# Sample attention of a hybrid decoder layer: gate products between score rounds, 8 KB page runs, and output rows scaled one group later

### What does this kernel compute?

```python
def fox_sample(q, k_new, v_new, lf_new, pool_k, pool_v, pool_lf, page_table):
    kp = pool_k[page_table].reshape(DB, -1, H, hd)      # 8 pages of 128 rows per sequence
    vp = pool_v[page_table].reshape(DB, -1, H, hd)
    ...
    s = jnp.einsum('bqhd,bkhd->bhqk', q, k_all).astype(jnp.float32) * SCALE
    s = s + c[:, :, P:, None] - c[:, :, None, :]        # forget bias
    s = jnp.where(mask, s, -jnp.inf)
    p = jax.nn.softmax(s, axis=-1)
    return jnp.einsum('bhqk,bkhd->bqhd', p.astype(v_all.dtype), v_all)

def dsw_sample(q, k_new, v_new, buf_k, buf_v):          # dilated windows over 1024 state rows
    ...
    out = dilated_attend(q, kb, vb, idx, valid)
    return out, kb[:, -L:], vb[:, -L:]

def merge_ffn(x, of, od, ga, gb, w_o_fox, w_o_dsw, w_out, norm2_g, w_gate, w_up, w_down):
    m = (jax.nn.sigmoid(ga) * (of.reshape(B, T, FOX_W) @ w_o_fox)
         + jax.nn.sigmoid(gb) * (od.reshape(B, T, DSW_W) @ w_o_dsw))
    h = x + m @ w_out
    u = rmsnorm(h, norm2_g)
    return h + (jax.nn.silu(u @ w_gate) * (u @ w_up)) @ w_down
```

### What was edited?

- Fox pages are loaded as 32 runs of 8 KB (four rows to a partition, every fourth partition for a page), four pages to one semaphore; the far window rows of a group are one transfer of 128 runs of 8 KB. Biases and window counts are laid in the same new order of rows.
- In the scores of groups 1 to 7, four gate products are laid between each two rounds. Those of the fox scores are the 12 that followed them; those of the window scores are taken from the 36 that followed.
- The output rows of group b are scaled by VectorE between the fourth and the fifth key transpose of group b+2, transposed by TensorE between the two score products of group b+2, and copied by ScalarE at the head of that step. They were scaled after the maxima of group b+1, right behind the outputs of group b.
- Some buffers move (first queries, keys and values of group 0). All values of group 0 are now loaded ahead but for the new rows and the windows; two far blocks of keys of group 1 are not loaded ahead any more. GpSimd loads the bias rows after the spread queries are moved (`qr_moved`).

```diff
+        def quad(rows_, s, a):
+            return rows_[a::4, s:s + 4, :].rearrange("p s n -> p (s n)")
...
-            def key(b, ch, page):
-                src = page_of(ck_v, page[ch]) if ch < NPG else window(sk_v, b, ch - NPG)
-                sp.dma_start(key_rows(b, ch), src).then_inc(k_in[ch], 16)
...
             def page_of(a, r):
-                return a[ds(r, 1)].rearrange("a g n -> (a g) n")
+                return a[ds(r, 1)].rearrange("a (i j) n -> (a i) (j n)", j=4)
...
+            def far(a, b):
+                return a[b, 512:1024].rearrange("(p j) n -> p (j n)", j=4)
...
+            def fox_keys(b, h, page):
+                for a in range(4):
+                    sp.dma_start(quad(GF, 4 * h, a), page_of(ck_v, page[4 * h + a])).then_inc(k_in[h], 16)
+
+            def dsw_keys(b):
+                dst = D0 if b == 0 else GD
+                sp.dma_start(dst[:, 0], near(sk_v, b)).then_inc(k_in[2], 16)
+                sp.dma_start(flat(dst[:, 1:NDW]), far(sk_v, b)).then_inc(k_in[3], 16)
+
+            def fox_values(b, h, page):
+                for a in range(4):
+                    sp.dma_start(value_quad(b, h, a), page_of(cv_v, page[4 * h + a])).then_inc(values_in(b, 0), 16)
...
                 if b >= 0 and b < DB - 2:
-                    for ch in range(NALL):
-                        if ch in (0, NPG):
-                            sp.wait_ge(sc_ps, 2 * (b + 1) + 1 + ch // NPG)
-                        key(b + 2, ch, following)
+                    sp.wait_ge(sc_ps, 2 * b + 3)
+                    for h in range(2):
+                        fox_keys(b + 2, h, following)
+                    sp.wait_ge(sc_ps, 2 * b + 4)
+                    dsw_keys(b + 2)
...
             pool.wait_ge(ncs_st, 32)
+            pool.wait_ge(qr_moved, 4)
             pool.dma_start(dswb, dsw_rows).then_inc(ln_in, 16)
...
             for b in range(DB - 1):
                 early, late, rest = ends_in(b)
+                if b:
+                    outT(b - 1)
                 halves_done(early)
...
                 probs_T(b + 1, 1)
-                outT(b)
                 probs_T(b + 1, 2)
...
             def keysT(b, ch):
...
+                part = ch // 4 if ch < NPG else 2 if ch == NPG else 3
+                dve.wait_ge(k_in[part], (64 if part < 2 else 16) * (b + 1))
                 V.transpose(key_rows(b, ch), key_rows(b, ch)).then_inc(kt_ok, 1)
...
             for b in range(DB - 1):
                 early, late, rest = ends_in(b)
-                for ch in range(NPG):
+                for ch in range(4):
+                    keysT(b + 1, ch)
+                if b:
+                    out_rows(b - 1)
+                for ch in range(4, NPG):
                     keysT(b + 1, ch)
...
                 softmax_max(b + 1)
-                out_rows(b)
                 splits_of(early + late)
+            out_rows(DB - 2)
...
                 for e in range(4):
+                    if e:
+                        fill(between // 3)
                     for c in range(NPAIR):
...
             for b in range(DB - 1):
-                scores(b + 1, 0)
-                fill(FILLS[0])
-                scores(b + 1, 1)
-                fill(FILLS[1])
+                scores(b + 1, 0, FILLS[0])
+                if b:
+                    out_rows_T(b - 1)
+                scores(b + 1, 1, FILLS[0])
+                fill(FILLS[1] - FILLS[0])
                 outputs(b)
                 probs_T(b + 1, 0)
                 fill(FILLS[2])
                 probs_T(b + 1, 1)
-                out_rows_T(b)
                 fill(FILLS[3])
```

More of the change, by code:

```diff
@@ L169, in program @@
         PTs = put([2, 2, TP], Z + 30976)
-        Q0 = put([2, 2, NPAIR * 2, DB, DS], Z + 11184)
-        D0 = put([NDW + 1, W], Z + 12208)
-        V0 = put([3, W], Z + 15360)
+        Q0 = put([2, 2, NPAIR * 2, DB, DS], SEL)
+        D0 = put([NDW + 1, W], Z + 11184)
+        V0 = put([4, W], Z + 14256)
         WR = put([4, 1024], Z)
@@ L209, in value_rows @@
         def value_rows(b, k, ch):
-            if b == 0 and k == 0 and 4 <= ch < 7:
+            if b == 0 and k == 0 and ch >= 4:
                 return V0[:, ch - 4, :]
@@ L215, in value_rows, with value_quad @@
             return key_rows(b, ch + k * NPG)
+        def quad(rows_, s, a):
+            return rows_[a::4, s:s + 4, :].rearrange("p s n -> p (s n)")
+        def value_quad(b, h, a):
+            if b == 0 and h == 1:
+                return quad(V0, 0, a)
+            return quad(Vf if b < DB - 1 else GF, 4 * h, a)
         def value_new(b, k):
@@ L308, in program @@
         lt_ps, lp_ok = sem("logf_pages_T_psum"), sem("logf_page_sums")
-        k0_in = sem("first_keys_in")
-        k_in = [sem(f"keys_in{s}") for s in range(NALL)]
+        k_in = [sem("keys_in_" + s) for s in ("fox_low", "fox_high", "near", "far")]
         x_moved = sem("x_stored_and_back")
@@ L386, in page_of, with near, flat @@
             def page_of(a, r):
-                return a[ds(r, 1)].rearrange("a g n -> (a g) n")
[L389 to L392, removed]
-            def key(b, ch, page):
-                src = page_of(ck_v, page[ch]) if ch < NPG else window(sk_v, b, ch - NPG)
-                sp.dma_start(key_rows(b, ch), src).then_inc(k_in[ch], 16)
-            def fox_values(b, page, n0, n1):
-                for n in range(n0, n1):
-                    sp.dma_start(value_rows(b, 0, n), page_of(cv_v, page[n])).then_inc(values_in(b, 0), 16)
+                return a[ds(r, 1)].rearrange("a (i j) n -> (a i) (j n)", j=4)
+            def near(a, b):
+                return a[b, 0:512].rearrange("(g r) n -> g r n", r=16)[:, 0:4, :]
+            def far(a, b):
+                return a[b, 512:1024].rearrange("(p j) n -> p (j n)", j=4)
+            def flat(rows_):
+                return rows_.rearrange("p s n -> p (s n)")
+            def fox_keys(b, h, page):
[8 more added lines that the diff above has]
+                    sp.dma_start(value_quad(b, h, a), page_of(cv_v, page[4 * h + a])).then_inc(values_in(b, 0), 16)
             def other_values(b):
@@ L404, in other_values @@
                 sp.dma_start(value_new(b, 1)[0:DS], vds_v[b, PAST - DS:PAST]).then_inc(values_in(b, 1), 16)
-                for d in range(NDW):
-                    sp.dma_start(value_rows(b, 1, d), window(sv_v, b, d)).then_inc(values_in(b, 1), 16)
+                dst = Vd if b < DB - 1 else GD
+                sp.dma_start(dst[:, 0], near(sv_v, b)).then_inc(values_in(b, 1), 16)
+                sp.dma_start(flat(dst[:, 1:NDW]), far(sv_v, b)).then_inc(values_in(b, 1), 16)
             def gate_weights(n):
@@ L423, in _ @@
             sp.wait_ge(fT_ps, 1)
-            for ch in range(NPG):
-                sp.dma_start(key_rows(0, ch), page_of(ck_v, page0[ch])).then_inc(k_in[ch], 16)
+            for h in range(2):
+                fox_keys(0, h, page0)
             gate_weights(3)
[L427 to L430, removed]
             gate_weights(4)
             sp.wait_ge(s_mx, 2 * 16)
-            for d in range(NDW):
-                sp.dma_start(key_rows(0, NPG + d), window(sk_v, 0, d)).then_inc(k0_in, 16)
-            fox_values(0, page0, 0, 7)
+            dsw_keys(0)
+            for h in range(2):
+                fox_values(0, h, page0)
             page = page_regs(1)
@@ L438, in _ @@
                 gate_weights(n)
+            sp.wait_ge(sts, 16 * 4)
+            sp.wait_ge(st_v, 16 * 2)
             sp.wait_ge(at_ok, 32)
-            fox_values(0, page0, 7, NPG)
             other_values(0)
             sp.wait_ge(sc_ps, 1)
-            for ch in range(NPG + 3):
-                key(1, ch, page)
+            for h in range(2):
+                fox_keys(1, h, page)
+            dsw_keys(1)
             following = page_regs(2)
@@ L463, in _ @@
                     sp.wait_ge(sc_ps, 2 * DB)
-                fox_values(b + 1, page, 0, NPG)
+                for h in range(2):
+                    fox_values(b + 1, h, page)
                 other_values(b + 1)
@@ L685, in logf_sums @@
                 act.wait_ge(cc_ps, 1)
-                nc.scalar.copy(ncs[0:64, 0:512], bank[5][0:64, :]).then_inc(cc_ok, 1)
-                nc.scalar.copy(ncs[0:64, 512:1024], bank[7][64:128, :]).then_inc(cc_ok, 1)
+                for h, pages in enumerate((bank[5][0:64, :], bank[7][64:128, :])):
+                    nc.scalar.copy(ncs[0:64, 512 * h:512 * h + 512].rearrange("p (j i a) -> p a i j", j=4, a=4),
+                                   pages.rearrange("p (a i j) -> p a i j", a=4, j=4)).then_inc(cc_ok, 1)
                 nc.scalar.copy(ncn[0:64], bank[6][0:64, 0:DS]).then_inc(cc_ok, 1)
@@ L730, in _ @@
                 if u == 6:
+                    act.wait_ge(ncs_st, 32)
                     act.wait_ge(qr_ps, 1)
@@ L831, in _ @@
             gate(GP, 0, 7)
-            act.wait_ge(qr_moved, 4)
-            gate(GP, 1, 4)
             w_hi(GP + 1, (GP + 1) % 2)
             act.wait_ge(sc_ps, 2)
+            gate(GP, 1, 4)
```

(9 more changed lines are left out.)

### Where does the old version spend its time?

How to read it: one execution, slowest core, us unless ns; L and a number is a source line. 1 busy time by engine, 2 the same in 40 slices (tenths; PEclk the granted TensorE clock), 3 DMA queues, 4 the chain that set the end, 5 groups by cost and what they waited for, 6 DMA issues and landing times.

```text
span 1014.6 us, 23418 instructions
## 1 busy us (share of the span) xinstructions
PE 957.1 (94%) x9670; PEld 849.5 (84%) x9670; DVE 532.2 (52%) x1120; ACT 349.7 (34%) x662; POOL 111.5 (11%) x176
## 2 busy tenths in 40 slices
PE   6999999988888888888999999999999999999998
PEld 5777777766666666666799999999999999999997
DVE  4445991567777556555366456554545445422221
ACT  7445442455553222222353343222222222211211
POOL 3320010111007304221000120000000000000000
PEclk9999999999998999999999999999999999999999
DMA  7967795652835699999765322222322230233321
GB/s 231 339 213 250 249 355 182 211 187 99 315 105 167 209 306 301 319 328 326 256 219 147 91 83 84 84 83 86 96 86 83 84 96 27 83 100 92 108 74 34
DMA packets 152885, 172.17 MB, mean 170 GB/s; under 512 B 11600, under 2 KB 116448, under 8 KB 151904
## 3 DMA queue, kind: packets, MB, share of 16 engines
q1 hardware_dynamic: 141712, 149.76, 45.6%
q10 hardware_dynamic: 6112, 15.05, 4.2%
q0 software_dynamic: 4976, 6.17, 2.0%
HBM read 161.74 MB, written 42.63 MB: 201 GB/s over the span
## 4 chain that ended last, share of the span: by engine, by line
PE 78%; DVE 14%; ACT 5%; issue 3%; DMA 0%; ACTq 0%; SPq 0%; DVEq 0%
PE bank L1307 42%; PE bank L1361 9%; PE bank L1454 6%; PE bank L1538 5%; PE bank L1629 4%; DVE buffer L1114 3%; ACT buffer L757 3%; DVE buffer L1099 2%; PE bank L1569 2%; DVE buffer L1085 1%; DVE wqkv_split L951 1%; DVE w_split L1072 1%; PE bank L1351 1%; PE bank L1505 1%; DVE buffer L1029 1%
## 5 line engine op out<-in xcount | busy, mean ns | idle before, releaser
L1307 PE MATMUL bank<-x_split,w_split 128*128 128x272 f32 x2016 | 253.6, 288 | 0.0
L1307 PEld LDWEIGHTS bank<-x_split,w_split 128*128 128x128 f32 x2016 | 253.5, 189 | 0.0
L1361 PE MATMUL bank<-wqkv_split,x_split 128*128 128x512 f32 x576 | 140.1, 401 | 4.7 <-ACT buffer L621 4.2
L1361 PEld LDWEIGHTS bank<-wqkv_split,x_split 128*128 128x128 f32 x576 | 108.2, 190 | 32.1 <-issue 6.9
L1307 PE MATMUL bank<-h_split,wd_split 128*128 128x272 f32 x1056 | 134.1, 288 | 0.0
L1307 PEld LDWEIGHTS bank<-h_split,wd_split 128*128 128x128 f32 x1056 | 132.8, 188 | 0.1
L1072 DVE TENSOR_TENSOR w_split<-buffer,w_split 128x1024 fp32r<-128x1024 f32 x75 | 99.6, 1328 | 62.5 <-ACT w_split L704 60.3
L1454 PEld LDWEIGHTS bank<-x_split,w_split 128*128 128x128 f32 x720 | 95.8, 192 | 26.3 <-issue 22.6
L1454 PE MATMUL bank<-x_split,w_split 128*128 128x272 f32 x720 | 112.1, 302 | 1.6 <-DVE w_split L1072 1.2
L704 ACT CAST w_split<-buffer 128x1024 fp32r<-128x1024 f32 x75 | 78.4, 1045 | 37.7 <-PE bank L1629 15.0
L1538 PE MATMUL bank<-buffer,buffer 32*8 32x288 f32 (+1 forms) x2048 | 53.9, 453 | 24.7 <-DVE buffer L1114 20.0
(11 more groups left out here) (216 smaller groups left out, 1074.7 us busy)
## 6 DMA issues: line engine op xcount, KB each, us to landing
buffer<-in_cache_k_fox SPq DMA_DIRECT2D x64, 256.0 KB, 4.8
buffer<-in_cache_v_fox SPq DMA_DIRECT2D x64, 256.0 KB
buffer<-in_w_in SPq DMA_DIRECT2D x12, 1024.0 KB, 6.8
buffer<-in_w_down SPq DMA_DIRECT2D x16, 704.0 KB, 4.7
buffer<-in_w_gate SPq DMA_DIRECT2D x22, 512.0 KB
buffer<-in_w_up SPq DMA_DIRECT2D x22, 512.0 KB
buffer<-in_state_k_dsw SPq DMA_DIRECT2D x40, 256.0 KB, 5.6
buffer<-in_state_v_dsw SPq DMA_DIRECT2D x40, 256.0 KB
```

The source lines that it names most:

```text
L1307: x = mm(banks[hf][:, 0:HALF], w(a, e), src[:, b, k, hf * HALF:(hf + 1) * HALF], start=(first and n == 0 and e == 0), stop=(last and n == ...
L1361: x = mm(bank[t][:, :], x_tile(a, 4 * kh + k, t), WQs[:, kh, b, k, :], start=(kh == 0 and n == 0 and k == 0), stop=(kh == 1 and n == 2 and ...
```

### How fast was the old version?

| | before |
|---|---|
| median of 3 runs | 1021.17 us (1016.99 to 1024.19) |
| the profiled execution | 1016.24 us, span 1014.6 us |
| mean granted clock of TensorE | 0.979 |
| TensorE matmuls busy | 957.1 us (94%) |
| VectorE busy | 532.2 us (52%) |
| ScalarE busy | 349.7 us (34%) |
| chain of work that ended last | PE 78%, DVE 14%, ACT 5%, issue 3% |

### Did it help?

The kernel now needs 0.65% more time.

| | before | after |
|---|---|---|
| median | 1020.1 us (14 runs, 1016.76 to 1024.19) | 1026.54 us (14 runs, 1021.37 to 1029.64) |
| ratio to before | | 1.0065, 95% interval 1.0052 to 1.0079 |
| the profiled execution | 1016.24 us, span 1014.6 us | 1025.2 us, span 1023.5 us |
| outputs of group 0 end at | 353.94 us | 361.33 us |
| outputs of group 6 end at | 497.76 us | 506.64 us |

The account below looks back on a forecast made before the run. TensorE (22.2 us) and the DMA engines (about 22 us) were to bound sample groups near 22.4 us. Gaining 1.7 us in each of seven, 12 us, less 1 or 2 us for later bias rows, gave 1009 us, range 997 to 1021.

Parts of the forecast that it names:

- the later load of the bias rows before the first group: Before the first sample group: bias rows loaded later may cost 1 or 2 us of the 12 us gain.
- the gain in the groups: Sample groups: with TensorE's transpose wait gone, both limits near 22.4 us, 1.7 us gained in each of seven, 12 us.
- returns to products: TensorE in sample groups: each return from scores to products costs about 0.2 us; five more give back 1.0 us.
- the forecast's second limit: DMA engines in sample groups: 7.7 MB needs 23.0 us at 334 GB/s, about 22 us with 8 KB packets.
- TensorE's own limit: TensorE in sample groups: 24.1 us a group becomes 21.2 without the wait, 22.2 us with five more returns.
- 8 KB runs: Sample groups' transfers: 8 KB packets estimated 6% quicker than 2 KB ones, hence about 22 us a group.
- The strongest way to the other side: Sample groups: 8 KB packets no better, four pages must land before first transpose; groups 1 us longer, 1028 us; slower 0.14.

### Why was the prediction wrong?

The forecast was 1009 us, faster by 1.2%; the kernel became slower by 0.65%, 1026.54 us. Two steps failed. That the kernel is slower at all comes from the first, the order on GpSimd (some 7.5 us); most of the distance to the forecast comes from the second, a gain of 12 us in the sample groups of which nothing came.

**The main cause of the slowdown** is the order in which GpSimd now works, and it was in the forecast, mis-sized. The forecast let the later load of the bias rows before the first group cost "1 or 2 us". It cost some 7.5 us: from the start of group 0's scores to the end of its outputs the change takes 43.0 us, the kernel before 36.0 us, and the change with that order alone put back (bias rows loaded at once, only the window counts waiting for the moved queries) 35.5 us. That last kernel took 1018.73 us, 0.9991 of before (0.997 to 1.0011): the whole slowdown is gone. The landing of the rows is in that term and was about right: they came 1.2 us too late. What else moves when GpSimd starts 9.8 us later is not in it. GpSimd had six gate multiplies to catch up on, and they went from under the scores of group 0, where VectorE has nothing on the chain, to the moment when VectorE adds the first bias. An addition of 128 x 4 values that takes 0.14 us took 6.15 us while they ran. With the loads put back to runs of 2 KB it was a weight split, 3.89 us against 1.22 us; the kernel took 1.0059 of before, which can't be told from the change's 1.0065.

The Trainium skill, "SBUF — State Buffer", section "SBUF: two separate sides", says that VectorE and GpSimd share a pair of ports, and that a VectorE instruction with two inputs in SBUF and a GpSimd instruction that reads SBUF lock each other out for a whole instruction. The trace agrees: the two stretched instructions read two SBUF operands. It shows more than one instruction's length, too: a multiply takes 1.35 us, and the addition waited through several.

**The second step that failed** is the gain in the groups, 1.7 us in each of seven, 12 us. It took the whole wait of TensorE for key transposes, 2.9 us a group, as gone, and set 1.0 us of returns to products against it. The wait is real, but only 1.0 us of it went: TensorE's scores waited 18.4 us for transposes in six groups before and 12.2 us after. In the same six groups the waits for issue grew from 1.9 to 5.0 us, and TensorE's busy time from 123.5 to 128.1 us. So the mean of a group went from 23.97 to 24.22 us. Three groups did fall to about 22 us, at a granted clock of 1.00 instead of 0.93, but two others grew to 29.4 and 26.6 us. Four things were missing from the sum:

- The transposes were to start when their keys land. They started as the outputs ended (1.8 us behind them before), because a weight split that waits for ScalarE stands ahead of them, and once (384.1 us) because the keys were late. The scaling of the output rows still stands in the chain, now between the transposes (0.49 us). What left the wait is little more than that split's 1.1 us: from the end of the outputs to the last of eight transposes it was 6.6 us before (425.5 to 432.1 us) and 5.1 us after (434.2 to 439.3 us).
- Time won in one group was lost in the next to stalls of TensorE for issue (2.44 and 1.71 us in the profile after; at most 0.57 us in these groups before) and to a granted clock of 0.65 to 0.72 for some 5 us behind idle stretches. Against the three short groups, the one of 29.4 us has 3.5 us more of busy time for the same matmuls and 3.9 us more of waits, the one of 26.6 us 3.2 and 1.4 us. With an eighth of the values loaded for five groups those stalls went, and four groups that loaded short values took 22.1 us at a clock of 1.00, against 24.8 us with full ones. So the transfers hold the mean, as the forecast's second limit (the time of a group's transfers) had it, but not through the data: TensorE hardly waits for a value or a key there.
- What TensorE waits for in these stalls are instructions. The trace keeps the packets of the instruction queue (queue 8, 16,384 bytes each): one ran from 400.19 to 401.22 us, and the stall that began at 400.20 ended at 402.65 us; one ran from 443.66 to 444.75 us, and the stall ended at 446.07 us. In the eight traces of this case all 35 gaps over 0.3 us that TensorE has for issue between 318 and 510 us end 1.2 to 1.5 us after such a packet, and they lie whole multiples of 256 of TensorE's instructions apart (to within one). That the packets come late because they queue behind the data is the likely reading, with the short values as its evidence; no row shows when a packet was asked for.
- SyncE's own time may count. With the reading of page numbers left out, five groups' worth, the kernel took 1014.84 us (0.9953, 0.9934 to 0.9972), with transfers as large as before; the interval just meets that of the same kernel with the reads (0.997 to 1.0011). And with short values one group took 26.7 us at a DMA share of 0.62: its keys were asked for late, and TensorE waited 5.8 us.

That the groups with short values took 22.1 us, where the forecast had 22.2 us for TensorE's own limit, is partly chance: 2.1 us of wait for transposes were still there, and the higher clock made up for it.

**8 KB runs** were estimated 6% quicker than 2 KB ones, and for the DMA engines this was not far off: what failed is that the groups would be shorter by it. The fall of the engines' time over the whole kernel, 0.9%, spreads over 149.76 MB, and only some 50 MB (pages and far window rows) changed their runs. Between kernels that differ in nothing else, the time of that queue's packets is 465.1 us with 2 KB and 458.5 us with 8 KB runs, and 463.8 and 455.6 us with the bias rows first: 4 to 5% of the 155 us or so that a third of the bytes stands for, an estimate by bytes. Yet with 2 KB runs in place of 8 KB, all else kept, the kernel took 1023.78 us (1.0059), which is the time of the change within the interval. The Trainium skill, "DMA: Bandwidth & Descriptors", section "Specifications", puts the size from which a transfer runs at line rate at 512 bytes, so neither length should lose. The two times of the kernel agree with that; the engines' own time shows a few per cent all the same.

**What was right:** each return of TensorE from scores to products costs 0.2 us. Four products between two rounds take 0.70 us at full clock, and four of 0.126 us (336 back to back took 42.15 us) are 0.50 us. With the products back behind the scores (and the bias rows first) the kernel took 1014.47 us, 0.9955 (0.9935 to 0.9976), against 0.9991 with them between. The strongest way to the other side that I gave, 1028 us, came near the time for another reason: it took bad runs of 8 KB and late landings as the cause, and the runs of 2 KB rule out the first.

**Open:** why the clock fell after an idle time of 1.69 us in one group (439.5 us) and not after 1.71 us in another (417.8 us), and how much of the loss in the long groups would go with the stalls alone.

### What carries over to other kernels?

When a wait moves one engine's start, follow the whole list of work behind that wait, and ask what it will run beside: here the late data cost 1.2 us and the arrears that came with it about 6 us. A wait that is shortened in a stage with a DMA share of 0.9 to 1.0 may come back under another name, so look at the mean over several groups, not at the best one. Time saved on the DMA engines is not time of the kernel: the size of packets is worth measuring by itself before a layout is turned over for it.

### What did the runs show of the hardware that was not expected?

- A VectorE addition of 128 x 4 float32 values took 6.15 us beside GpSimd's multiplies of 128 x 544 (1.29 us where the last of them was ending), 0.14 us otherwise; splits of 128 x 1024 took 3.89, 6.33 and 6.74 us beside them, 1.22 us otherwise. VectorE instructions that read PSUM kept their 0.41 us beside the same multiplies.
- SyncE took 472 ns (median) to issue a page in 8 KB runs on every fourth partition and 332 ns in 2 KB runs on all, at 256 KB each; the median time to landing was 4.4 us with the one and 4.2 us with the other, all else equal (4.8 us in the kernel before).
- TensorE's gaps for issue, 0.3 to 4.6 us long, end 1.2 to 1.5 us after a packet of 16,384 bytes of the instruction queue and lie multiples of 256 of its instructions apart (35 gaps in eight traces). None stood in four groups with short values, at a DMA share of 0.61 to 0.75.
- The rounds of fox scores (32 matmuls of 288 columns) took 0.68 us at a granted clock of 1.00; before, after each idle stretch of about 3.1 us, four rounds took 4.3 us at 0.60 or 0.61.
